# A gate block in every group, and the last scan beside the first half of ssm_out

### Which function is being tuned?

```python
u = rmsnorm(x, g_mix)
proj = u @ w_in          # conformer GLU | two gates | z | xBC | dt
cconv = silu(layernorm(causal_dwconv(a * sigmoid(b), width=31)))
branch_a = cconv @ conf_w_pw + conf_b_pw
xbc_c = silu(causal_dwconv(xbc, width=4))
y, new_h = ssd_scan(xs, dt, a_neg, bm, cm, ssm_h)    # 8 groups of 4 heads, chunks of 128
y = rmsnorm_per_group((y + xs * ssm_d) * silu(z))
branch_b = y @ ssm_w_out
h = x + (sigmoid(gate_A) * branch_a + sigmoid(gate_B) * branch_b) @ w_out
h = h + relu(rmsnorm(h) @ w_up)**2 @ w_down          # then a final rmsnorm
```

### Which lines change?

The blocks of w_in are put in another order: each group has a fifth block, its gate block, and the eight gate blocks after the groups are gone. The group loops are written out. The exponentials of chunk 0, the first two taps of the convolution (ScalarE) and its next five (VectorE) are put behind the group's last blocks. The last scan runs beside the first four blocks of ssm_out. For these the high and low parts of y of groups 0 to 3 are written over u (`ra_hi`, `ra_lo`) in two halves of columns, the first when TensorE has done the first half of the last gate tile. The right sides of the later stages change places (`ra` and `rb`).

```diff
# TensorE
-            with pe.Fori(1, GROUPS) as g:
+            for g in range(1, GROUPS):
                 group(g, True)
-            group(GROUPS, True)
-            with pe.Fori(2, 4) as i:
-                for s in range(2):
-                    fill(blk(s, B_GATES + 2 * i + s), ra_hi, ra_lo, 0)
+            p = GROUPS - 1
+            ssd_1(0, p)
+            for j in range(4):
+                for m in range(2):
+                    off = off_of(p)
+                    def y_arrives(n):
+                        pe.wait_ge(ys_ready, n + 1)
+                    fill(blk(j % 2, B_SSM + j), ra_hi, ra_lo, 0, m, m + 1,
+                         between=y_arrives if (j, m) == (0, 0) else off if (j, m) == (2, 0) else None)
+                    after_tile(j, m, p)
...
-            fill_late(blk(0, B_SSM), rb_hi, rb_lo, ys_ready, 0)
-            for i in range(1, 4):
-                fill(blk(i % 2, B_SSM + i), rb_hi, rb_lo, 0)
-            fill_late(blk(0, B_SSM + 4), ra_hi, ra_lo, ys_ready, KT)
+            fill_late(blk(0, B_SSM + 4), rb_hi, rb_lo, ys_ready, 2 * KT)
+            fill(blk(1, B_SSM + 5), rb_hi, rb_lo, 0)
+            def after_tile(j, m, p):
+                if j < 2:
+                    c = 2 * j + m
+                    ssd_2(c, p)
+                    if c < NCH - 1:
+                        ssd_1(c + 1, p)
+                elif (j, m) == (2, 0):
+                    decode_in(p)
+                elif (j, m) == (2, 1):
+                    decode_mid(p)
+                elif (j, m) == (3, 0):
+                    decode_end(p)
+                elif (j, m) == (3, 1):
+                    decode_stat(p)
# ScalarE, in group g
                 act.activation(halves(zh[:, 0, :]), main(0), ACT.Copy, scale=0.5).then_inc(tile_free[0], 1)
-                if ssd:
-                    y_rstd(p)
...
                 act.activation(halves(zh[:, 1, :]), main(1), ACT.Tanh, scale=0.5).then_inc(tile_free[1], 1)
+                hi_of(b + 5)
+                if ssd:
+                    y_rstd(p)
+                conv01(g)
+                gate(g, 0)
+                if ssd:
+                    ssd_decay(0, g)
+                if g == GROUPS - 1:
+                    act.wait_ge(y_in, 64)
+                    act.wait_ge(u_half, 1)
+                    for k in range(KT):
+                        y_high(k, slice(0, H2), y_ld0[:, k, 0:H2], ra_hi)
+                gate(g, 1)
# ScalarE, behind the last scan
+            act.wait_ge(y_in, 16 * 7)
             act.wait_ge(d_yn_s, GROUPS)
+            for k in range(KT):
+                y_high(k, slice(0, T), y_ld1[:, k, :] if k < 6 else y_sb[:, k - 6, :], rb_hi)
# VectorE
-            TAPS_BEFORE, TAPS_AFTER = (0, 2, 4, 4), (1, 4, 3, 4)
+            TAPS_BEFORE, TAPS_AFTER, TAPS_AHEAD = (0, 4, 3, 4), (4, 3, 2, 3), 5
...
+                lo_of(b + 5)
+                if conv:
+                    decode_norm(p)
+                conv = Conv31(g)
+                conv.start()
+                conv.taps(TAPS_AHEAD)
+            dve.wait_ge(st_st, 16 * GROUPS)
+            for k in range(KT):
+                y_low(k, slice(0, T), y_ld1[:, k, :] if k < 6 else y_sb[:, k - 6, :], rb_hi, rb_lo, 2 * KT + k)
# GpSimd
+            for g in range(1, GROUPS):
+                p = g - 1
+                save_conv_state(g)
+                if g + 1 < GROUPS:
+                    load_conv_state(g + 1)
+                store_hp(p)
+                load_decay(g)
+                add_cc(p)
+                conf_prefix(g)
+                if g + 1 < GROUPS:
+                    load_conf_state(g + 1)
+                save_conf_state(g)
+                store_states(p)
+                store_yn(p)
+                pool.wait_ge(st_st, 16 * g)
+                pool.wait_ge(yn_st, 16 * g)
+                load_states(g)
+                if g == GROUPS - 1:
+                    pool.wait_ge(sil_ready, 4 * GROUPS)
+                    for q in range(4):
+                        pool.dma_start(y_ld0[:, 2 * q:2 * q + 2, :], y_dram[q]).then_inc(y_in, 16)
+                store_gates(g)
# order of the weight blocks
-                   _cols(w_in, (P * g, P), (D_MODEL + P * g, P))]
-    blocks += [_cols(w_in, (gate0 + P * i, P), (gate0 + D_MODEL + P * i, P)) for i in range(8)]
+                   _cols(w_in, (P * g, P), (D_MODEL + P * g, P)),
+                   _cols(w_in, (gate0 + P * g, P), (gate0 + D_MODEL + P * g, P))]
```

More of the change, by code:

```diff
@@ L178, in hybrid_layer @@
         (dt_v, dt_e, dt_z, dt_z2, dt_p, dt_r, dt_t, scan_keep), _ = views(*[(T,)] * 8, at=ssd_at)
[L180 to L184, removed]
+        gates_sb = zh
+        (b_sum,), _ = views((KT, T))
+        y_ld0 = b_sum
+        SIL_AT = 8 * XW
+        (y_ld1,), y1_end = views((3 * 2, T), at=SIL_AT)
+        assert y1_end <= SIL_AT + 4 * XW + 2 * T
+        (g_in,), _ = views((2, 2 * T), at=SIL_AT)
+        g_in = g_in.rearrange("p a (j t) -> p a j t", j=2)
+        (xc, l_sq), ln_at = views((KT, T), (2, T), at=8812)
         (l_mean, l_ssum, l_rstd, pw_m), _ = views((T,), (T,), (T,), (2, T), at=ln_at)
-        g_in, pw_a = y_ld, l_sq
+        pw_a = l_sq
         (x_in,), _ = views((2, T), at=ln_at)
@@ L302, in hybrid_layer @@
         gates_st = [sem(f"gates_st{s}") for s in range(2)]
-        y_in = [sem(f"y_in{s}") for s in range(2)]
+        y_in = sem("y_in")
         ys_hi = sem("ys_hi")
@@ L532, in _ @@
             pool.wait_ge(acum_st, 16)
-            load_decay(0, first=True)
+            load_decay(0)
+            save_conf_state(0)
+            store_gates(0)
             pool.wait_ge(nat_ready, 1)
@@ L551, in _ @@
[L551 to L569, removed]
@@ L590, in _ @@
+            p = GROUPS - 1
+            store_hp(p)
+            for q in range(3):
+                pool.dma_start(y_ld1[:, 2 * q:2 * q + 2, :], y_dram[4 + q]).then_inc(y_in, 16)
+            add_cc(p)
+            for s_out in (ssd_st, cc_st, cout_st, sout_st):
+                pool.wait_ge(s_out, 16 * GROUPS)
             for m in range(2):
                 pool.wait_ge(gates_st[m], 16 * GROUPS)
-            pool.wait_ge(ys_ready, 2 * GROUPS)
+            for i in range(2):
+                pool.dma_start(xc[:, 4 * i:4 * i + 4, :], cc_dram[4 * i:4 * i + 4].rearrange("a p n -> p a n"))\
+                    .then_inc(cc_in, 16)
@@ L595, in _ @@
+            store_states(p)
+            pool.wait_ge(ys_ready, 3 * KT)
             for m in range(KT):
@@ L603, in _, with fill @@
                 pool.dma_start(x_in[:, m % 2, :], x_all[:, m * T:(m + 1) * T]).then_inc(x_in2[m % 2], 16)
+            pool.wait_ge(st_st, 16 * GROUPS)
         @block.tensor
         def _(pe):
-            def fill(b, rhs_hi, rhs_lo, t0, m0=0, m1=2, between=None):
+            def fill(b, rhs_hi, rhs_lo, t0, m0=0, m1=2, between=None, half=None):
                 bs, be, count = b
@@ L616, in fill @@
                     for hf in range(2):
+                        if half and hf:
+                            last.then_inc(half, 1)
                         for k in range(KT):
@@ L750, in decode_end, with off_of @@
                 pe.matmul(pt[:, 0:NDEC], ones[:, :], d_ssum[:, SEQ:T], start=True, stop=True).then_inc(d_stat, 1)
-            def group(g, ssd):
-                p = g - 1
+            def off_of(p):
                 def spread_off(n):
@@ L760, in spread_off, with group @@
                         decode_off(n - OFF_FROM)
+                return spread_off
+            def after_tile(j, m, p):
[12 more added lines that the diff above has]
+                    decode_stat(p)
+            def group(g, ssd):
+                p = g - 1
                 if ssd:
                     ssd_1(0, p)
-                for j in range(4):
+                for j in range(PER_GROUP):
+                    b = PER_GROUP * g + j
                     for m in range(2):
-                        if not ssd and j == 0 and m == 0:
+                        if b == 0 and m == 0:
                             pe.wait_ge(dt_act, 1)
[L769 to L775, removed]
-                        elif ssd and (j, m) == (2, 0):
-                            decode_in(p)
-                        elif ssd and (j, m) == (2, 1):
-                            decode_mid(p)
-                        elif ssd and (j, m) == (3, 0):
-                            decode_end(p)
+                        fill(blk(b % 2, b), ra_hi, ra_lo, 0, m, m + 1,
+                             between=off_of(p) if ssd and (j, m) == (2, 0) else None,
+                             half=u_half if (b, m) == (B_SSM - 1, 1) else None)
+                        if ssd:
+                            after_tile(j, m, p)
             group(0, False)
@@ L828, in _ @@
             last.then_inc(l_stat2, 1)
+            for i in range(2, 4):
+                fill(blk(i % 2, B_SSM + 4 + i), rb_hi, rb_lo, 0)
+            fill_late(blk(0, B_PW), ra_hi, ra_lo, cc_split, 0)
             for i in range(1, 4):
```

(219 more changed lines are left out.)

254 lines of the change are left out of this document (98 added, 156 removed).

### What did one profiled run look like?

One profiled execution on the slowest core, in us unless ns is written; L12 is line 12 of the kernel. 1 busy time (PEld: TensorE's weight loads), 2 busy tenths in 40 slices (PEclk: granted clock), 3 DMA queues, 4 the chain that ended last, 5 costly groups with the idle time before them and its releaser, 6 DMA issues.

```text
span 1288.5 us, 24537 instructions
## 1 busy us (share of the span) xinstructions
PE 1224.4 (95%) x9582; PEld 1196.5 (93%) x9582; DVE 802.0 (62%) x1050; ACT 642.8 (50%) x1276; POOL 134.6 (10%) x230
## 2 busy tenths in 40 slices
PE   3999999999999898999999999999999999999996
PEld 2999989898989898998999999999999999999995
DVE  6739979897989897998733455654432432432443
ACT  6446677657575757666534454544422422422432
POOL 1110212121121212021121000000000000000000
PEclk9989989998999999999999999999999999999998
DMA  4451643526362635355285422533222222222201
GB/s 159 148 155 67 168 157 110 198 98 207 107 194 96 184 139 154 129 166 186 99 296 193 151 97 81 207 106 111 99 75 90 99 76 89 98 75 88 98 33 69
DMA packets 31331, 165.87 MB, mean 129 GB/s; under 512 B 4384, under 2 KB 4512, under 8 KB 17968
## 3 DMA queue, kind: packets, MB, share of 16 engines
q1 hardware_dynamic: 14832, 97.52, 20.8%
q0 software_dynamic: 16448, 67.63, 17.2%
HBM read 131.79 MB, written 24.42 MB: 121 GB/s over the span
## 4 chain that ended last, share of the span: by engine, by line
PE 76%; DMA 7%; DVE 6%; issue 5%; ACT 4%; ACTq 0%; DVEq 0%; POOL 0%; POOLq 0%
PE main L622 60%; PE main L643 8%; DMA dec<-acum_scratch 6%; PE py L694 2%; PE py L713 2%; PE ph L701 1%; DVE dec L1435 1%; DVE arena L1416 1%; DVE arena L1332 1%; PE py L699 1%; ACT arena L955 1%; PE pt L682 1%; PE ps L683 0%; ACT w_hi L881 0%; ACT dec L972 0%
## 5 line engine op out<-in xcount | busy, mean ns | idle before, releaser
L622 PE MATMUL main<-ra_hi,w_hi 128*128 128x272 f32 x1856 | 551.2, 297 | 1.3 <-DVE w_lo L1241 1.3
L622 PE MATMUL main<-ra_hi,w_lo 128*128 128x272 f32 x1856 | 540.6, 291 | 0.0
L622 PE MATMUL main<-ra_lo,w_hi 128*128 128x272 f32 x1856 | 537.1, 289 | 0.0
L622 PEld LDWEIGHTS main<-ra_hi,w_hi 128*128 128x128 f32 x1856 | 354.1, 191 | 2.0 <-ACT a_neg L913 1.5
L622 PEld LDWEIGHTS main<-ra_lo,w_hi 128*128 128x128 f32 x1856 | 354.0, 191 | 0.2
L622 PEld LDWEIGHTS main<-ra_hi,w_lo 128*128 128x128 f32 x1856 | 352.4, 190 | 0.0
L1241 DVE TENSOR_TENSOR w_lo<-w_raw,w_hi 128x2048 fp32r<-128x2048 f32 x88 | 201.5, 2290 | 106.8 <-ACT w_hi L881 106.8
L881 ACT ACTIVATE w_hi<-w_raw 128x2048 fp32r<-128x2048 f32 x88 | 167.9, 1908 | 121.0 <-PE main L622 99.4
L622 PE MATMUL main<-rb_hi,w_lo 128*128 128x272 f32 x672 | 194.7, 290 | 0.0
L622 PE MATMUL main<-rb_hi,w_hi 128*128 128x272 f32 x672 | 193.5, 288 | 0.5 <-ACT arena L1203 0.5
L622 PE MATMUL main<-rb_lo,w_hi 128*128 128x272 f32 x672 | 193.2, 288 | 0.0
(11 more groups left out here) (279 smaller groups left out, 1595.1 us busy)
## 6 DMA issues: line engine op xcount, KB each, us to landing
w_raw<-in_w_all SPq DMA_DIRECT2D x88, 1024.0 KB, 4.9
dec<-mask_f POOLq DMA_DIRECT2D x8, 1088.0 KB, 5.1
dec<-acum_scratch POOLq DMA_DIRECT2D x16, 544.0 KB, 9.4
dec<-in_ssm_state POOLq DMA_DIRECT2D x8, 1024.0 KB, 6.7
out_hs<-dec POOLq DMA_DIRECT2D x8, 1024.0 KB, 4.3
dec<-acum_scratch POOLq DMA_DIRECT2D x16, 272.0 KB, 4.2
y_scratch<-dec POOLq DMA_DIRECT2D x8, 544.0 KB, 5.0
gate_scratch<-arena POOLq DMA_DIRECT2D x16, 272.0 KB, 3.0
```

The costliest lines, as they stand in the source:

```text
L622: last = pe.matmul(psum[t % 2][:, hf, 0:H2], w[:, bs, at:at + P], x[:, k, hf * H2:(hf + 1) * H2], start=(k == 0 and j == 0), stop=(k == KT ...
```

### What were the times without the change?

| what | value |
|---|---|
| median of the runs (lowest to highest) | 1287.31 us (1283.47 to 1288.2) |
| the profiled execution's own time | 1289.96 us |
| its span | 1288.5 us |
| mean granted TensorE clock | 0.981 |
| TensorE matmul busy | 1224.4 us (95%) |
| VectorE busy | 802.0 us (62%) |
| ScalarE busy | 642.8 us (50%) |
| GpSimd busy | 134.6 us (10%) |

### What was predicted before the run?

TensorE was taken to bound the kernel, 1224 of 1288 us busy. The sum was 1287.3 - 40 (groups) + 18 (first boundary) + 13 (second boundary) = 1278 us, range 1262 to 1292.

### Did it help?

Change in run time: -0.84%.

The changed kernel took 1275.77 us (median of five runs, 1274.76 to 1276.77), the kernel before 1287.31 us beside it. The ratio is 0.9916 with a 95% interval of 0.9897 to 0.9936: faster by 0.8%. The kernel before spreads more than that from run to run: the median of 14 later runs of it, beside the experiments, was 1283.7 us, so the gain is 8 to 13 us.

The account below looks back on a forecast made before the run.

Parts of the forecast that it names:

- all three parts: Groups save 40 us; the first ssm_out boundary gives back 18 us, the last group's norm 13 us.
- The groups: Fifth block covers the decay broadcast, exponentials go ahead of the scan: ceiling 7 x 6.5 = 45 us, 40 expected.
- The clean group: Group without waits or clock dip, from the last scan beside gate blocks: about 63.2 us, 6.5 less than 69.7.
- small waits: Some 0.7 us left in each group, lowering the groups' saving from 45 to 40 us.
- the way to a slower kernel: Waits in groups persist, VectorE busy some 61 us of each; only 25 us saved, about 1293; slower 0.11.
- The first boundary: First half of ssm_out: y loads queue behind group 6's y store and state load; stall about 13 us, 18 in all.
- the 2 to 3 us of catching up: At the first half of ssm_out, time after the 13 us stall, besides about 3 us at low clock.
- The second boundary: Last group's norm directly after the fourth ssm_out block: root, product, high and low parts 9.5 us, clock 3; 13.

### Why was the prediction right?

The forecast was 1278 us, faster by 9 us, with a range of 1262 to 1292. Measured were 1275.77 against 1287.31 us, 11.5 us faster. The mechanism was right in the main for all three parts; that the parts met their numbers this closely owes something to errors that cancelled, as told below.

**The main cause.** A group of the kernel before took 6.3 us longer than the same work takes in the changed kernel. Some 5 of these came from the broadcast of the decays, which landed 3.6 to 5.6 us after the next scan had begun: 2.7 us of wait on the average and 2.2 us of half clock behind it. Another 1.1 us was a wait at the sum-of-squares product. The gate block put into each group covers both: the broadcast lands 6.2 to 8.6 us ahead of the scan. The groups gain 41 us by this, and two new stalls around the first half of ssm_out give 28 us back. The kernel before, given only a shorter broadcast (its mask load left out), took 1256.6 us against 1283.7 without any gate block in its groups. The changed kernel, with the broadcast held back until it landed 8.3 to 11.2 us after the scan's start, took 1344.0 us, with 46.6 us of waits for ScalarE's copies again. Written-out loops alone moved nothing (1283.68 against 1283.7 us).

**The groups: 40 us forecast, 41.3 measured.** The clean group was worked out from the last scan of the trace before, which ran beside gate blocks: eight tiles of 6.03 us and 14.9 us for the scan's own matmuls, 63.2 us. The changed kernel's groups take 75.6 us with the fifth block, 63.5 without its 12.1. That the sum came out is in part luck. The forecast took seven groups at 6.5 us, less 0.7 us of small waits that it kept in hand in each. From the second group on the changed kernel has no such waits. But only six groups lost 6.3 us before, 38 us together; the first scan was not held up (its broadcast landed 2.3 us ahead of it), and up to the second one only some 3 us were gained. The last scan was also taken to have no waits before, and it had three of some 1 us each, with the clock at 1.00. That VectorE's load would bring waits, the way to a slower kernel, did not come; its work of some 64 us spreads over 75.6.

**The first boundary: 18 us forecast, 18.2 measured.** This is the start of ssm_out. The forecast followed GpSimd's program order: the loads of y of groups 0 to 3 stand behind a store of group 6's y, which waits for a root that ScalarE now takes later. TensorE waited 15.3 us, and its first tile took 8.95 us instead of 6.03. The pieces were off in opposite directions: the store took 8.1 us, not 5 (a weight load of 1 MB, in flight from 623.1 to 629.6 us, now runs beside it and did not before), and the 2 to 3 us of catching up behind the wait did not show. With only the four loads moved ahead of those stores the wait was 4.2 us and the kernel took 1264.7 us, which shows the cause.

**The second boundary: 13 us forecast, about 12 measured.** This is the start of the second half of ssm_out. The norm of the last group follows the fourth ssm_out block with nothing to run beside it: a wait of 9.9 us (9.5 forecast), and 14.24 instead of 12.1 us for the first block after it. The forecast added up root, norm, a high part and six low parts. What it did not see is the store of the last states, queued behind two large loads: it landed 1.8 us after the first high part was done, and the low parts started on its landing. Without it the chain would have ended the wait after some 8.1 us (an estimate, 9.9 - 1.8), so 9.9 met 9.5 in part by luck. With the sum-of-squares product one tile earlier and this store moved up, the wait was 6.9 us and the kernel 1273.2 us, and the low parts again started on the store's landing.

**The last scan before.** Its three small waits show in its length: from its chunk 0 to chunk 3 it took 27.7 us where the changed groups take 24.3. These 3.4 us are part of why the first stretch lost 24.7 us and not the 28.1 of its two waits and the slow tile.

**The clock.** After a wait TensorE pays a second time. In the windows view of the changed kernel (us of each engine with count, then granted clock, DMA share, GB/s) the granted clock is at half, 1.2 of 2.4 GHz, in the last part of the wait for the loads of y and for 6 us into the new work:

```profile
640.00:645.00 5.00, 0.00 (x0) 0.00 (x0) 0.00 (x0) 0.00 (x0) 0.00 (x0) 0.50 1.00 393
645.00:648.00 3.00, 1.72 (x8) 1.75 (x8) 2.31 (x7) 2.78 (x9) 0.00 (x0) 0.50 0.05 22
648.00:650.00 2.00, 2.00 (x10) 2.00 (x10) 1.84 (x6) 2.00 (x7) 0.55 (x1) 0.50 0.09 37
650.00:652.00 2.00, 2.00 (x11) 2.00 (x10) 2.00 (x6) 2.00 (x10) 0.00 (x0) 0.50 0.26 102
652.00:655.00 3.00, 3.00 (x25) 3.00 (x23) 3.00 (x6) 2.56 (x5) 0.00 (x0) 0.95 0.00 0
```

The price was 1.6 to 2.9 us each time, whether the wait was 2, 10 or 15 us (by the length of the tile or block behind the two new waits, and for the groups before by what a scan took from chunk 0 to chunk 3 beyond 24.3 us and its wait). This is why one wait of 15.3 us cost 18.2 us, while six waits of 2.1 to 3.2 us, 16.3 us together, cost 29.7 us: in the trace before, busy time at half clock hid the rest. The Trainium skill, page TensorE: Matmul & The Clock Gate, section "Part 1: The HAM clock gate", says that "the default state is throttled, and activity releases the throttle"; the windows above agree, with 0.50 while no matmul runs and 0.95 after some 6 us of them.

### What carries over to other kernels?

Work that only fills TensorE is best put where a transfer must land: a block of independent products moved between a broadcast and its user gained 41 us here without one matmul less. Ask first whether the transfer itself can be shorter: with the mask load left out and no work moved, the kernel took 1256.6 us, less than the changed one (a bound and no solution, since the mask is needed). Price the place that the filler leaves as well: without the gate blocks, a chain of stores, loads and splits (15.3 us) and one of a norm and a state store (9.9 us) lay open. When transfers share one issuing engine, read its program order as part of the data flow; the loads that the next stage needs stood behind a store and a state load that it did not need, and four lines moved up gave 11 us. When an engine waits for two things, check both ends: the profile named ScalarE for a wait that ended 0.03 us after a store had landed and 2.7 us after ScalarE's part was done.

### What did the runs show of the hardware?

- Short waits cost more than they last, but not always. In the kernel before, each of six waits of 2.1 to 3.2 us was followed by time at half clock, the longest by about 6 us, while its waits of 1.1 us left the clock at 1.00. The kernel's runs spread from 1278.2 to 1289.2 us, and its profiled spans of 1288.5 and 1278.3 us came with mean clocks of 0.981 and 0.992; the changed kernel's five runs lie within 2.0 us. That the spread comes from how often the clock falls is likely from these pairs, and was not tested.
- Transfers that two engines issue share the bandwidth. The 544 KB store of y is issued within 1.6 us of the 1 MB store of the states in both kernels. In the groups before, no weight load was in flight beside the two, and they took 5.0 and 4.3 us as the medians; in the groups of the changed kernel a 1 MB weight load of SyncE runs beside them, and they took 8.6 us each, in all seven groups; that the weight load is the reason was not tested by itself. The last of four 544 KB loads landed 8.7 us after its issue beside a 1 MB state load, and 11.5 us beside the two stores and a weight load.
